# A two-layer hybrid decoder trunk: where the RG-LRU branch stands in a step, and where its gate weights lie

## The chip, the cores and the metric

The kernel runs on all 8 cores of one Trainium2 chip. Each core computes one batch element of four (core number modulo 4), so that every element is computed twice and the cores never talk to each other. The metric is the device time in microseconds of the slowest core. All times below are of that kind or are read from the trace of that core.

## The reference, cut to what matters

```
for l in range(2):                                    # DEPTH
    h = rms_norm(x) * (1 + scale) + shift             # x: (4, 4096, 1024)
    u = h @ w_in[l]                                   # 1024 -> 5120
    rg_x, rg_z, ml_x, ml_o, ml_z = split(u)           # 1024 columns each
    # RG-LRU branch
    xc = causal_conv4(rg_x)
    r = sigmoid(block_diag(xc, w_a) + b_a)            # 8 blocks of 128 x 128
    i = sigmoid(block_diag(xc, w_x) + b_x)
    a = exp(-8 r softplus(-lam)); v = sqrt(1 - a*a) * (i * xc)
    y_rg = scan(h_t = a_t h_{t-1} + v_t) * silu(rg_z)
    # mLSTM branch
    xm = silu(causal_conv4(ml_x))
    q, k, v = block_diag(xm, w_q), block_diag(xm, w_k), block_diag(ml_x, w_v)
    cell = chunkwise_mlstm(q, k, v, gates)            # 4 heads, chunks of 128 tokens, one state per head
    y_ml = head_rms_norm(sigmoid(ml_o) * cell) * silu(ml_z)
    x = x + gate * (concat(y_rg, y_ml) @ w_out[l])    # 2048 -> 1024
out = rms_norm(x)
```

## The kernel before, in words

Activations are kept transposed: 128 partitions hold 128 features, the free dimension holds time. The 4096 tokens of a core are cut into 16 tiles of T = 256 tokens; each tile goes through layer 0 and layer 1, which gives 32 steps (`sidx`). A feature vector of 1024 is 8 chunks `c` of 128 partitions x 256 columns.

**Weights** do not stay in SBUF. Per step eight "pieces" are streamed from HBM into a ring of three slots (`ring`, line 118 on): pieces 0 to 4 are the five 1024-column parts of `w_in` (rg_x, rg_z, ml_x, ml_o, ml_z), piece 5 holds all small matrices (w_a, w_x of the RG-LRU; w_q, w_k, w_v, w_if of the mLSTM; 15 DMAs), pieces 6 and 7 are the two halves of `w_out`. `load_piece` issues them on the POOL queue, `release` frees a slot once its piece's last use has been emitted and at once issues the next piece in ORDER (0, 1, 2, 5, 3, 4, 6, 7); the issue itself waits on POOL until TensorE has really finished with the slot.

**Order of work.** There is no scheduler: each engine executes its instructions in the order in which this Python program emits them, and waits in that order. A step is:

1. normalise x into `hb`;
2. `win_chunk(0, c)` for 8 chunks (8 matmuls of 256 columns each into one of three rotating PSUM banks `psg`), each followed by an ACT copy into `rgx`; release piece 0;
3. `win_chunk(1, c)` with `sigmoid_from` (three ACT passes Exp, Ln, Exp, each on the result of the one before) and a DVE multiply into `zsr`; release piece 1;
4. `win_chunk(2, c)` with an ACT copy into `mlx`; release piece 2;
5. the mLSTM convolution as four matmuls with diagonal matrices (`diag_build` makes them on ACT and DVE, `conv_mm` applies them), SiLU, q, k, v, the gates;
6. the long stage: the mLSTM cell of 2 chunks x 4 heads, written as a list `ml_sched` of 32 pieces (for each of 8 iterations: A1 and B1 on TensorE, A2 and B2 on the others), is emitted three pieces at a time (`ml_emit(per_gap)`), and between them stand one stage of the RG-LRU branch (two batches `bt` of four chunks, seven places each for something between) and one `fill_pair()`, which takes two chunks of piece 3 or 4 through matmuls and sigmoid, pass by pass in pairs. ml_sched's rest, the remaining fills and release of piece 5 come last;
7. POOL multiplies the cell by `sgo`, ACT squares it, per-head norm into `yT[8:16]`;
8. the output projection (16 matmuls for each of 8 chunks), residual, and for layer 1 the final norm and the store.

The RG-LRU stages are: diagonals (ACT 8, DVE 8 operations); convolution into `bX` (ACT 4); cast `xcb` (DVE 4), then 8 gate matmuls, each read by an ACT Exp into `bR` or `bI`; Ln and Exp of both (ACT 8, two chunks each); `bA` and `bM` (ACT 8) with a DVE multiply; Ln and Exp of `bM` (ACT 4); DVE multiply and four scans (line 756); copy of the last column into `rgh` on ACT and multiply by `zsr` into `yT` on DVE.

In the cell, iteration i needs the PSUM bank `psND`, which is read last by the DVE multiply `cell<-psND,rec` of iteration i-1.

Of the kernel before, what the change touches and what calls it, by code (L numbers as in the profile page):

```python
# [109 lines left out]
def build_nc(nt=NT, nl=NL, dbg=None):  # L110
# [18 lines left out]
    with contextlib.ExitStack() as es:  # L129
# [14 lines left out]
        rstd = SB("rstd", [128, T], F32)  # L144
        rstd_b = Buf("rstd")
        lnr = SB("lnr", [128, T], F32)
        lnr_b = Buf("lnr")
# [203 lines left out]
        def load_piece(si, l, piece):  # L351
# [6 lines left out]
            elif piece == 5:  # L358
                fw.dma("pool", key, r[:, 0:1024].rearrange("p (h e) -> p h e", h=8),
                       w_a_d[l].rearrange("h d e -> d h e"), reads=[xl_b], writes=[ring_b[si]])  # L360
                fw.dma("pool", key, r[:, 1024:2048].rearrange("p (h e) -> p h e", h=8),
                       w_x_d[l].rearrange("h d e -> d h e"), writes=[])
# [50 lines left out]

        try:
# [4 lines left out]
          for sidx, (ti, l) in enumerate(steps):  # L419
# [57 lines left out]
              for c in range(8):  # L477
                  pb, pbb = win_chunk(1, c)
                  s = c % 2
                  sz = tmp[s][1]  # L480
                  sigmoid_from(sz[:], pb[:, 0:T], [pbb], tmp_b[s][1])
                  TT("dve", zsr[:, c, :], pb[:, 0:T], sz[:], ALU.mult, [pbb, tmp_b[s][1]], [zsr_b[c]])
              release(sidx, 1)
              for c in range(8):
                  pb, pbb = win_chunk(2, c)
                  CP("act", mlx[:, c, 4:4 + T], pb[:, 0:T], [pbb], [mlx_b[c]])
              CP("pool", halo_ml[l][:], mlx[:, :, T + 1:T + 4], mlx_b, [halo_ml_b[l]])
              release(sidx, 2)

              sw, swb = get_small()  # L490
              w_a3 = sw[:, 0:1024].rearrange("p (h e) -> p h e", h=8)
              w_x3 = sw[:, 1024:2048].rearrange("p (h e) -> p h e", h=8)
              w_q4 = sw[:, 2048:4096].rearrange("p (h dc e) -> p h dc e", h=4, dc=2)
              w_k4 = sw[:, 4096:6144].rearrange("p (h dc e) -> p h dc e", h=4, dc=2)
              w_v4 = sw[:, 6144:8192].rearrange("p (h dc e) -> p h dc e", h=4, dc=2)
              w_if3 = sw[:, 8192:8384].rearrange("p (kc g) -> p kc g", kc=24)

# [170 lines left out]
              fill_pos = [0]  # L668

              def fill_pair():  # L670
                  k = fill_pos[0]
                  if k >= 8:
                      return
                  fill_pos[0] += 1
                  piece = 3 if k < 4 else 4
                  c0 = (k % 4) * 2
                  banks = []
                  for c in (c0, c0 + 1):
                      banks.append(win_chunk(piece, c))
                  outs = []  # L680
                  for ii, c in enumerate((c0, c0 + 1)):
                      pb, pbb = banks[ii]
                      if piece == 3:
                          o_, ob_ = sgo[:, c, :], sgo_b[c]
                      else:
                          o_, ob_ = tmp[ii][1][:], tmp_b[ii][1]
                      outs.append((o_, ob_))
                      ACT(o_, pb[:, 0:T], AF.Exp, [pbb], [ob_], scale=-1.0)
                  for (o_, ob_) in outs:
                      ACT(o_, o_, AF.Ln, [ob_], [ob_], bias=1.0)  # L690
                  for (o_, ob_) in outs:
                      ACT(o_, o_, AF.Exp, [ob_], [ob_], scale=-1.0)
                  if piece == 4:
                      for ii, c in enumerate((c0, c0 + 1)):
                          pb, pbb = banks[ii]
                          TT("dve", zsm[:, c, :], pb[:, 0:T], outs[ii][0], ALU.mult, [pbb, outs[ii][1]], [zsm_b[c]])
                  if k == 3:
                      release(sidx, 3)
                  if k == 7:
                      release(sidx, 4)  # L700
# [2 lines left out]
              for bt in range(2):
                  cs = [bt * NB + ci for ci in range(NB)]
                  for ci, c in enumerate(cs):
                      diag_build(ci, c, O_RCW)
                  ml_emit(per_gap)
# [1 line left out]
                  for ci, c in enumerate(cs):
                      pb, pbb = conv_mm(ci, c, rgx, rgx_b)  # L710
                      ACT(bX[:, ci, :], pb[:, 0:T], AF.Identity, [pbb, par_b], [bX_b[ci]], bias=pcol(l, O_RCB)[:, c:c + 1])
                  ml_emit(per_gap)
                  fill_pair()
                  for ci, c in enumerate(cs):
                      CP("dve", xcb[:, ci, :], bX[:, ci, :], [bX_b[ci]], [xcb_b[ci]])
                  gb = []
                  for ci, c in enumerate(cs):
                      pr, prb = gen_bank()
                      MM(pr[:, 0:T], w_a3[:, c, :], xcb[:, ci, :], True, True, [swb, xcb_b[ci]], [prb])
                      ACT(bR[:, ci, :], pr[:, 0:T], AF.Exp, [prb, par_b], [bR_b[ci]], scale=-1.0, bias=dv[:, l, c:c + 1])  # L720
                      pi_, pib = gen_bank()
                      MM(pi_[:, 0:T], w_x3[:, c, :], xcb[:, ci, :], True, True, [swb, xcb_b[ci]], [pib])
                      ACT(bI[:, ci, :], pi_[:, 0:T], AF.Exp, [pib, par_b], [bI_b[ci]], scale=-1.0, bias=dv[:, l, 8 + c:9 + c])
                  ml_emit(per_gap)
                  fill_pair()
                  for hf in range(2):
                      sl = slice(2 * hf, 2 * hf + 2)
                      ACT(bR[:, sl, :], bR[:, sl, :], AF.Ln, bR_b[sl], bR_b[sl], bias=1.0)
                      ACT(bI[:, sl, :], bI[:, sl, :], AF.Ln, bI_b[sl], bI_b[sl], bias=1.0)
                  for hf in range(2):  # L730
                      sl = slice(2 * hf, 2 * hf + 2)
                      ACT(bR[:, sl, :], bR[:, sl, :], AF.Exp, bR_b[sl], bR_b[sl], scale=-1.0)
                      ACT(bI[:, sl, :], bI[:, sl, :], AF.Exp, bI_b[sl], bI_b[sl], scale=-1.0)
                  ml_emit(per_gap)
                  fill_pair()
                  for ci, c in enumerate(cs):
                      ACT(bA[:, ci, :], bR[:, ci, :], AF.Exp, [bR_b[ci], par_b], [bA_b[ci]], scale=dv[:, l, 24 + c:25 + c])
                      ACT(bM[:, ci, :], bR[:, ci, :], AF.Exp, [bR_b[ci], par_b], [bM_b[ci]], scale=dv[:, l, 32 + c:33 + c])
                  for hf in range(2):
                      sl = slice(2 * hf, 2 * hf + 2)  # L740
                      TT("dve", bI[:, sl, :], bI[:, sl, :], bX[:, sl, :], ALU.mult, bI_b[sl] + bX_b[sl], bI_b[sl])
                  ml_emit(per_gap)
                  fill_pair()
                  for hf in range(2):
                      sl = slice(2 * hf, 2 * hf + 2)
                      ACT(bM[:, sl, :], bM[:, sl, :], AF.Ln, bM_b[sl], bM_b[sl], scale=-1.0, bias=1.0)
                  for hf in range(2):
                      sl = slice(2 * hf, 2 * hf + 2)
                      ACT(bM[:, sl, :], bM[:, sl, :], AF.Exp, bM_b[sl], bM_b[sl], scale=0.5)
                  ml_emit(per_gap)  # L750
                  fill_pair()
                  for hf in range(2):
                      sl = slice(2 * hf, 2 * hf + 2)
# [139 lines left out]
```

How the kernel before makes its waits and increments, by code:

```python
    def _wait(self, e, key, val):  # L48
        if self.seen[e].get(key, 0) >= val:
            return
        self.eng[e].wait_ge(self.sems[key], val)
        self.seen[e][key] = val
# [16 lines left out]
    def op(self, e, ins_fn, reads=(), writes=(), signal=True):  # L69
        xr = [b for b in reads if b.excl]
        if xr:
            reads = [b for b in reads if not b.excl]
            writes = list(writes) + xr
        self.deps(e, reads, writes)
        ins = ins_fn(self.eng[e])
        n = self.cnt[e] + 1
        if signal:
            ins.then_inc(self.sems[e], 1)
            self.cnt[e] = n
        for b in writes:
            b.lw = (e, n)
            b.rd = {}
        for b in reads:
            if b.rd.get(e, 0) < n:
                b.rd[e] = n
        return ins
# [1 line left out]
    def dma(self, q, key, out, in_, reads=(), writes=()):  # L88
        if key not in self.sems:
            self.sems[key] = self.nc.alloc_semaphore("d_" + key)
            self.cnt[key] = 0
        self.deps(q, reads, writes)
        ins = self.eng[q].dma_start(out=out, in_=in_)
        v = self.cnt[key] + 16
        ins.then_inc(self.sems[key], 16)
        self.cnt[key] = v
        for b in writes:
            b.lw = (key, v)
            b.rd = {}
        for b in reads:
            if not b.norec:
                b.rd[key] = v
        return ins
```

## Time and profile before

| | us |
|---|---|
| median of 2 runs | 6556.22 (6542.25 to 6570.19) |
| the profiled execution | 6578.64 |
| its span on the slowest core (core 3) | 6577.6 |
| spans of the 8 cores | 6492.8 to 6577.6 |
| PE matmul busy | 3996.2 (61%) |
| ACT busy | 3212.5 (49%) |
| DVE busy | 2711.4 (41%) |
| POOL busy | 1173.2 (18%) |

Mean granted TensorE clock by core is 0.720 to 0.738. DMA moved 603.41 MB at a mean of 92 GB/s. PE is TensorE's matmuls, ACT is ScalarE, DVE is VectorE, POOL is GpSimd, SP is the queue that loads x and stores the output. No engine is near a full share: the shares are an average over the eight parts of a step, which have different limits, and the work in each part is a chain over several engines that all execute in order. Times in the text are microseconds from the start of the span. The step that is read closely is one of layer 1, from about 3181 to 3395.

### The profile page before, as it was taken

How to read it: one execution, taken by the hardware profiler on the slowest of the kernel's cores; microseconds unless marked ns; L12 is line 12 of the kernel's file. 1: busy time of each engine (PE TensorE's matmuls, PEld its weight loads, DVE VectorE, ACT ScalarE, POOL GpSimd, SP SyncE). 2: the span in 40 equal slices, each digit the busy share in tenths (PEclk: the TensorE clock that was granted, in tenths of full speed). 3: DMA queues.
4: the chain of work that ended last, by engine and by line, in shares of the span. 5: the costliest groups of instructions: out<-in, count | busy, mean ns of one | idle time of the engine just before them, and what ended most of it. 6: DMA issues, size and time to landing. Idle time of an engine off the chain costs nothing.

```text
span 6577.6 us, 93200 instructions; the slowest of 8 cores (6492.8 to 6577.6 us)
## 1 busy us (share of the span) xinstructions
PE 3996.2 (61%) x26496; PEld 2759.5 (42%) x26496; DVE 2711.4 (41%) x6899; ACT 3212.5 (49%) x8678; POOL 1173.2 (18%) x1876
## 2 busy tenths in 40 slices
PE   8665655655556665666656566665666655666565
PEld 8443433434334443444434344443343433444343
DVE  0334443344444344443444434344443434434444
ACT  0454445545455454454545455454554545545454
POOL 0111211111122111111212121111221211211121
PEclk9876777777778677666667767676676767667766
DMA  5667446566366566455664465663565654555743
GB/s 164 87 95 110 71 76 101 89 103 97 65 96 97 91 96 99 73 86 91 95 112 75 72 102 87 103 103 66 89 96 87 101 90 74 95 91 90 116 75 61
DMA packets 549729, 603.41 MB, mean 92 GB/s; under 512 B 176240, under 2 KB 307568, under 8 KB 549232
## 3 DMA queue, kind: packets, MB, share of 16 engines
q0 software_dynamic: 502784, 538.49, 53.1%
q1 hardware_dynamic: 46448, 58.95, 3.2%
q8 instruction: 231, 3.78, 0.2%
q14 instruction: 266, 2.18, 0.1%
HBM read 1119.06 MB, written 16.78 MB: 173 GB/s over the span
## 4 chain that ended last, share of the span: by engine, by line
PE 42%; issue 18%; ACT 18%; DVE 13%; DMA 7%; ACTq 1%; DVEq 0%; POOL 0%; SPq 0%; POOLq 0%
PE psg L287 33%; PE psM L287 4%; DMA ring<-w_in 4%; ACT tmp L265 4%; PE psND L287 3%; DMA xT_sb<-xT 3%; ACT bM L265 2%; ACT bX L265 2%; DVE tmp L276 2%; ACT dg L265 2%; DVE C L276 2%; ACT bR L265 1%; DVE yT L268 1%; DVE cell L268 1%; ACT sq L265 1%
## 5 line engine op out<-in xcount | busy, mean ns | idle before, releaser
L287 PE MATMUL psg<-hb,ring 128*128 128x256 bf16 x10240 | 1589.1, 319 | 217.9 <-ACT hb L265 119.2
L287 PEld LDWEIGHTS psg<-hb,ring 128*128 128x128 bf16 x10240 | 1148.7, 114 | 631.5 <-issue 356.1
L287 PE MATMUL psg<-yT,ring 128*128 128x256 bf16 x4096 | 632.4, 314 | 112.2 <-DVE yT L268 107.8
L287 PEld LDWEIGHTS psg<-yT,ring 128*128 128x128 bf16 x4096 | 453.0, 111 | 272.1 <-issue 171.8
L287 PE MATMUL psND<-pT,vx 128*128 128x128 bf16 x512 | 138.5, 277 | 642.9 <-DVE cell L268 638.9
L265 ACT ACTIVATE tmp<-psg 128x256 f32<-128x256 f32 x640 | 236.7, 376 | 566.7 <-PE psg L287 560.5
L265 ACT ACTIVATE tmp<-tmp 128x256 f32<-128x256 f32 x1152 | 436.7, 414 | 109.9 <-DVE yT L268 55.7
L272 DVE TENSOR_SCALAR kw<-psVK,wst 128x256 bf16<-128x256 f32 x256 | 123.5, 483 | 823.2 <-ACT vx L280 810.4
L93 POOL DMA_DIRECT2D ring<-w_in x160 | 148.1, 926 | 1714.8 <-DMA xT_sb<-xT 915.2
L265 ACT ACTIVATE sq<-xT_sb 128x256 bf16<-128x256 f32 x256 | 96.0, 410 | 631.8 <-DMA xT_sb<-xT 361.1
L268 DVE TENSOR_TENSOR zsr<-psg,tmp 128x256 f32<-128x256 f32 x256 | 108.8, 425 | 594.1 <-ACT tmp L265 594.1
L287 PEld LDWEIGHTS psND<-pT,vx 128*128 128x128 bf16 x512 | 62.5, 122 | 685.7 <-issue 683.0
L272 DVE TENSOR_SCALAR dg<-ident,pv_sb 128x128 bf16<-128x128 bf16 x1024 | 206.1, 254 | 330.2 <-ACT dg L265 327.4
L287 PE MATMUL psg<-mlx,dg 128*128 128x256 bf16 x1024 | 201.6, 369 | 216.2 <-DVE dg L272 152.9
L265 ACT ACTIVATE sgo<-psg 128x256 f32<-128x256 f32 x256 | 98.3, 384 | 473.2 <-PE psg L287 473.2
L93 POOL DMA_DIRECT2D ring<-w_out x64 | 61.0, 953 | 1485.2 <-PE psg L287 1485.2
L265 ACT ACTIVATE dg<-ident,pv_sb 128x128 bf16<-128x128 bf16 x1024 | 311.8, 388 | 0.0
L287 PE MATMUL psM<-sq,inv 128*128 128x256 bf16 x384 | 117.2, 324 | 281.6 <-ACT sq L265 281.1
L287 PE MATMUL psg<-mxc,ring 128*128 128x256 bf16 x1024 | 218.2, 378 | 110.7 <-ACT qkv L280 80.2
L287 PE MATMUL psg<-sq,inv 128*128 128x256 bf16 x256 | 59.7, 414 | 363.8 <-ACT sq L265 363.8
L268 POOL TENSOR_TENSOR qs<-qkv,eb 128x256 bf16<-128x256 bf16 x256 | 176.4, 689 | 497.2 <-PE psND L287 290.9
L265 ACT ACTIVATE sq<-cell 128x256 bf16<-128x256 f32 (+1 forms) x160 | 114.4, 715 | 296.6 <-DVE cell L276 287.1
(127 smaller groups left out, 8328.6 us busy)
## 6 DMA issues: line engine op xcount, KB each, us to landing
ring<-w_in POOLq DMA_DIRECT2D x160, 2048.0 KB, 19.5
ring<-w_out POOLq DMA_DIRECT2D x64, 2048.0 KB, 14.1
ring<-w_ada SPq DMA_DIRECT2D x12, 2048.0 KB, 10.5
xT_sb<-xT SPq DMA_DIRECT2D x32, 512.0 KB, 6.2
ring<-ml_w_q POOLq DMA_DIRECT2D x128, 128.0 KB, 9.8
ring<-ml_w_k POOLq DMA_DIRECT2D x128, 128.0 KB, 9.8
ring<-ml_w_v POOLq DMA_DIRECT2D x128, 128.0 KB, 9.8
oT<-cell SPq DMA_DIRECT2D x16, 1024.0 KB, 6.6
```

The source lines that it names most:

```text
L93: ins = self.eng[q].dma_start(out=out, in_=in_)
L265: return fw.op("act", lambda e: e.activation(out=out, in_=in_, func=func, **kw_), reads, writes)
L268: return fw.op(eng, lambda e: e.tensor_tensor(out=out, in0=in0, in1=in1, op=op), reads, writes)
L272: return fw.op(eng, lambda e: e.tensor_scalar(out=out, in0=in0, scalar1=s1, scalar2=None, op0=op0), reads, writes)
L276: return fw.op("dve", lambda e: e.scalar_tensor_tensor(out=out, in0=in0, scalar=scalar, in1=in1, op0=op0, op1=op1), reads, writes)
L287: return fw.op("pe", lambda e: e.matmul(out, lhsT=lhsT, rhs=rhs, start=start, stop=stop), reads, writes, signal=signal)
```

## The change: what it does

The weights w_a and w_x (2048 columns) leave piece 5 and get a buffer of their own, `rgw`, filled by two DMAs on the POOL queue (`load_rgw`): once before the first step, and then, within each step, for the layer of the next one. To make room in SBUF, `rstd` and `lnr` become names for two of the `tmp` tiles. The three loops over pieces 1, 2 and the fills of pieces 3 and 4 become 32 tasks (8 each, in the order rgz, mlx, mlo, mlz), emitted two at a time between the stages of the RG-LRU branch, which now directly follows part 2 of the step. The mLSTM convolution, q, k, v come after all of that, and the cell's 32 pieces are emitted one after the other with nothing between. Sigmoids are no longer taken in pairs. ORDER is unchanged.

```
+        rgw = SB("rgw", [128, 2048], BF16)
+        rstd, rstd_b = tmp[0][2], tmp_b[0][2]
+        lnr, lnr_b = tmp[1][2], tmp_b[1][2]
...
             elif piece == 5:
-                (the two DMAs of w_a and w_x)
...
+        def load_rgw(l_):
+            fw.dma("pool", "rgw", rgw[:, 0:1024].rearrange("p (h e) -> p h e", h=8),
+                   w_a_d[l_].rearrange("h d e -> d h e"), writes=[rgw_b])
+            fw.dma("pool", "rgw", rgw[:, 1024:2048].rearrange("p (h e) -> p h e", h=8),
+                   w_x_d[l_].rearrange("h d e -> d h e"), writes=[])
+            rgw_b.lw = ("rgw", fw.cnt["rgw"])
...
+        load_rgw(steps[0][1])
...
+              def rg_gen(bt):
+                  (the RG-LRU stages of one batch, word for word as they
+                   stood between ml_emit and fill_pair, with a yield where
+                   those two stood: 7 yields; MM reads rgw_b, not swb)
...
+              def t_rgz(c):
+                  pb, pbb = win_chunk(1, c)
+                  s_ = c % 2
+                  sz = tmp[s_][1]
+                  sigmoid_from(sz[:], pb[:, 0:T], [pbb], tmp_b[s_][1])
+                  TT("dve", zsr[:, c, :], pb[:, 0:T], sz[:], ALU.mult, [pbb, tmp_b[s_][1]], [zsr_b[c]])
+                  if c == 7:
+                      release(sidx, 1)
+
+              def t_mlx(c):
+                  pb, pbb = win_chunk(2, c)
+                  CP("act", mlx[:, c, 4:4 + T], pb[:, 0:T], [pbb], [mlx_b[c]])
+                  if c == 7:
+                      CP("pool", halo_ml[l][:], mlx[:, :, T + 1:T + 4], mlx_b, [halo_ml_b[l]])
+                      release(sidx, 2)
+
+              def t_mlo(c):
+                  pb, pbb = win_chunk(3, c)
+                  sigmoid_from(sgo[:, c, :], pb[:, 0:T], [pbb], sgo_b[c])
+                  if c == 7:
+                      release(sidx, 3)
+
+              def t_mlz(c):
+                  (as t_rgz, with piece 4, zsm and release(sidx, 4))
+
+              wtasks = [(f_, c) for f_ in (t_rgz, t_mlx, t_mlo, t_mlz) for c in range(8)]
...
+              w_emit(2)
+              for bt in range(2):
+                  for _ in rg_gen(bt):
+                      w_emit(2)
+                  w_emit(2)
+              w_emit(len(wtasks))
+              if sidx + 1 < len(steps):
+                  load_rgw(steps[sidx + 1][1])
+
+              sw, swb = get_small()
...
-              def fill_pair(): ...
-              per_gap = max(1, (len(ml_sched) + 13) // 14)
-              for bt in range(2): (RG-LRU stages, ml_emit(per_gap), fill_pair())
               ml_emit(len(ml_sched))
-              while fill_pos[0] < 8:
-                  fill_pair()
               release(sidx, 5)
```

## Rows read from the trace of the kernel before

**Rows 1.** The page's chain that ended last: share of the span by engine.
```profile
PE 42%; issue 18%; ACT 18%; DVE 13%; DMA 7%; ACTq 1%; DVEq 0%; POOL 0%; SPq 0%; POOLq 0%
```
**Rows 2.** Windows: length, busy (x instructions) of PE, PEld, DVE, ACT, POOL, then PEclk, DMA, GB/s.
```profile
3196.10:3215.50 19.40, 17.93 (x128) 13.23 (x128) 3.40 (x8) 11.79 (x34) 12.69 (x17) 0.81 1.35 199
3245.30:3338.10 92.80, 53.89 (x332) 36.22 (x332) 43.46 (x117) 51.52 (x148) 16.92 (x29) 0.66 0.36 62
```
**Rows 3.** Timeline of POOL over two steps: start, length, operation, [idle before, releaser].
```profile
3049.97 1.41 POOL L273 TENSOR_SCALAR lftri<-tri_sb,nlf 128x128 f32<-128x128 f32 x4 [25.76 <-ACT nlf L265]
...
3144.28 2.17 POOL L268 TENSOR_TENSOR cell<-cell,sgo 128x256 f32<-128x256 f32 x2 [3.01 <-DVE cell L268]
...
3196.28 0.20 POOL L281 COPY halo_rg<-rgx 128x24 bf16<-128x24 bf16 x1 [14.29 <-ACT rgx L280]
...
3243.79 1.41 POOL L273 TENSOR_SCALAR lftri<-tri_sb,nlf 128x128 f32<-128x128 f32 x4 [26.61 <-ACT nlf L265]
...
3338.28 2.17 POOL L268 TENSOR_TENSOR cell<-cell,sgo 128x256 f32<-128x256 f32 x2 [3.02 <-DVE cell L268]
```
**Rows 4.** Timeline of ACT: sigmoids singly and in a pair, ends of the stages.
```profile
3197.55 0.38 ACT L265 ACTIVATE tmp<-psg 128x256 f32<-128x256 f32 x1 [1.40 <-PE psg L287]
...
3198.86 0.37 ACT L265 ACTIVATE tmp<-psg 128x256 f32<-128x256 f32 x1
...
3215.48 2.44 ACT L265 ACTIVATE dg<-ident,pv_sb 128x128 bf16<-128x128 bf16 x8
...
3305.53 1.32 ACT L265 ACTIVATE tmp<-tmp 128x256 f32<-128x256 f32 x4
...
3344.75 1.91 ACT L265 ACTIVATE sq<-cell 128x2048 bf16<-128x2048 f32 x1 [0.28 <-issue]
```
**Rows 5.** Timeline of ACT: the RG-LRU stages of the first batch.
```profile
3256.20 1.78 ACT L265 ACTIVATE bX<-psg,pv_sb 128x256 f32<-128x256 f32 x4
...
3262.30 0.47 ACT L265 ACTIVATE bR<-psg,dv 128x256 f32<-128x256 f32 x1 [0.68 <-PE psg L287]
...
3264.82 0.52 ACT L265 ACTIVATE bI<-psg,dv 128x256 f32<-128x256 f32 x1
...
3270.95 0.62 ACT L265 ACTIVATE bR<-bR 128x512 f32<-128x512 f32 x1
...
3274.59 0.62 ACT L265 ACTIVATE bI<-bI 128x512 f32<-128x512 f32 x1
...
3283.91 0.50 ACT L265 ACTIVATE bA<-bR,dv 128x256 f32<-128x256 f32 x1
```
**Rows 6.** Timeline of DVE: the last cell iteration and the scans.
```profile
3333.30 0.41 DVE L268 TENSOR_TENSOR cell<-psND,rec 128x256 f32<-128x256 f32 x1
...
3335.58 0.75 DVE L276 SCALAR_TENSOR_TENSOR C<-C,dec,psC 128x512 f32<-128x512 f32 x1 [1.87 <-PE psC L287]
...
3337.72 0.41 DVE L268 TENSOR_TENSOR cell<-psND,rec 128x256 f32<-128x256 f32 x1
...
3341.52 2.67 DVE L756 TENSOR_TENSOR_SCAN bM<-bA,rgh,bI 128x256 f32<-128x256 f32 x4
```
**Rows 7.** Timeline of PE: two pairs of w_in chunks, and one B1.
```profile
3258.01 1.91 PE L287 MATMUL psg<-hb,ring 128*128 128x256 bf16 x16
...
3292.51 0.24 PE L287 MATMUL psND<-pT,vx 128*128 128x128 bf16 x1
...
3293.17 0.42 PE L287 MATMUL psC<-vx,kw 128*128 128x256 bf16 x2
...
3301.53 3.62 PE L287 MATMUL psg<-hb,ring 128*128 128x256 bf16 x16
```
**Rows 8.** The page's DMA issues (KB each, median us to landing) and a costliest group.
```profile
L93 POOL DMA_DIRECT2D ring<-w_in x160 | 148.1, 926 | 1714.8 <-DMA xT_sb<-xT 915.2
...
ring<-w_in POOLq DMA_DIRECT2D x160, 2048.0 KB, 19.5
ring<-w_out POOLq DMA_DIRECT2D x64, 2048.0 KB, 14.1
```

More of the change, by code:

```diff
@@ L143, in build_nc @@
         hb_b = [Buf("hb%d" % c) for c in range(8)]
[L144 to L147, printed above, removed]
+        rgw = SB("rgw", [128, 2048], BF16)
+        rgw_b = Buf("rgw")
         rgx = SB("rgx", [128, 8, 4 + T], BF16)
@@ L358, in load_piece @@
             elif piece == 5:
[L359 to L362, printed above, removed]
+                first = True
                 for wi, wd in enumerate((w_q_d, w_k_d, w_v_d)):
@@ L366, in load_piece @@
                         fw.dma("pool", key, r[:, o:o + 512].rearrange("p (dc e) -> p dc e", dc=2),
-                               wd[l, h].rearrange("(dc p) e -> p dc e", p=128), writes=[])
+                               wd[l, h].rearrange("(dc p) e -> p dc e", p=128),
+                               reads=([xl_b] if first else []), writes=([ring_b[si]] if first else []))
+                        first = False
                 fw.dma("pool", key, r[:, 8192:8384].rearrange("p (kc g) -> p kc g", kc=24),
@@ L476, in build_nc @@
                   dump([(cell[:], rgx[:, :, 4:4 + T], rgx_b)])
[L477 to L496, printed above, removed]
+              w_a3 = rgw[:, 0:1024].rearrange("p (h e) -> p h e", h=8)
+              w_x3 = rgw[:, 1024:2048].rearrange("p (h e) -> p h e", h=8)
               def diag_build(ci, c, wcol_off):
@@ new lines, in t_mlo @@
+              def t_mlo(c):
[4 more added lines that the diff above has]
+              def t_mlz(c):
+                  pb, pbb = win_chunk(4, c)
+                  s_ = c % 2
+                  sz = tmp[s_][1]
+                  sigmoid_from(sz[:], pb[:, 0:T], [pbb], tmp_b[s_][1])
+                  TT("dve", zsm[:, c, :], pb[:, 0:T], sz[:], ALU.mult, [pbb, tmp_b[s_][1]], [zsm_b[c]])
+                  if c == 7:
+                      release(sidx, 4)
@@ new lines, in build_nc, with w_emit @@
+              wtasks = [(f_, c) for f_ in (t_rgz, t_mlx, t_mlo, t_mlz) for c in range(8)]
+              wpos = [0]
+              def w_emit(n):
+                  for _ in range(n):
+                      if wpos[0] < len(wtasks):
+                          f_, c_ = wtasks[wpos[0]]
+                          wpos[0] += 1
+                          f_(c_)
+              w_emit(2)
[3 more added lines that the diff above has]
+                  w_emit(2)
@@ L514, in build_nc @@
+              w_emit(len(wtasks))
+              if sidx + 1 < len(steps):
+                  load_rgw(steps[sidx + 1][1])
+              sw, swb = get_small()
+              w_q4 = sw[:, 2048:4096].rearrange("p (h dc e) -> p h dc e", h=4, dc=2)
+              w_k4 = sw[:, 4096:6144].rearrange("p (h dc e) -> p h dc e", h=4, dc=2)
+              w_v4 = sw[:, 6144:8192].rearrange("p (h dc e) -> p h dc e", h=4, dc=2)
+              w_if3 = sw[:, 8192:8384].rearrange("p (kc g) -> p kc g", kc=24)
               for bt in range(2):
@@ L666, in ml_emit @@
                           ml_pos[0] += 1
[L668 to L700, printed above, removed]
@@ L702, in build_nc @@
-              per_gap = max(1, (len(ml_sched) + 13) // 14)
[L703 to L707, printed above, removed]
-                  fill_pair()
[L709 to L753, printed above, removed]
-                      TT("dve", bI[:, sl, :], bI[:, sl, :], bM[:, sl, :], ALU.mult, bI_b[sl] + bM_b[sl], bI_b[sl])
-                  for ci, c in enumerate(cs):
-                      fw.op("dve", lambda e: e.tensor_tensor_scan(out=bM[:, ci, :], data0=bA[:, ci, :], data1=bI[:, ci, :],
-                                                                  initial=rgh[l][:, c:c + 1], op0=ALU.mult, op1=ALU.add),
-                            [bA_b[ci], bI_b[ci], rgh_b[l][c]], [bM_b[ci]])
-                  ml_emit(per_gap)
-                  fill_pair()
-                  for ci, c in enumerate(cs):
-                      CP("act", rgh[l][:, c:c + 1], bM[:, ci, T - 1:T], [bM_b[ci]], [rgh_b[l][c]])
-                      TT("dve", yT[:, c, :], bM[:, ci, :], zsr[:, c, :], ALU.mult, [bM_b[ci], zsr_b[c]], [yT_b[c]])
```

54 lines of the change are left out of this document (53 added, 1 removed).

## The prediction

> **What bounds the kernel now.** I read the page's chain of waits first: 42% of it is TensorE, but 18% issue, 18% ACT and 13% DVE [rows 1]. No engine is the bound everywhere, so the price of this change has to be read stage by stage. The POOL timeline then gives the rhythm. From the first `lftri` of a step to the last cell multiply there are 94.3 us in a layer-0 step (3144.28 - 3049.97) and 94.5 us in the layer-1 step after it (3338.28 - 3243.79) [rows 3]. The pattern is regular, and what one step shows can be multiplied by 32.
>
> Two windows of the layer-1 step matter [rows 2]. In the first, 19.4 us long, TensorE is busy for 17.9: pieces 1 and 2 run almost at TensorE's own pace. In the second, 92.8 us, nothing is full: TensorE 53.9, ACT 51.5, DVE 43.5, at a granted clock of 0.66. There the cell, the RG-LRU and the fills are interleaved, and each in-order queue makes one chain wait for another. The change takes the second window apart: the cell is left alone, everything else goes to the first window. Two new lengths are therefore to be found: **S1**, from the last `rgx` copy (3196.2, where POOL's halo copy starts [rows 3]) to the start of the mLSTM diagonals (3215.48 [rows 4]), now 19.3 us; and **S3**, from the end of the gates (about 3245.3, the window's start) to the ACT square of the cell (3344.75 [rows 4]), now 99.4 us. Together 118.7. What lies between and after them keeps its instructions.
>
> **S3 after: the cell alone.** The last iteration in the trace has no neighbour: its `cell` multiply starts 4.42 us after that of the iteration before (3337.72 - 3333.30 [rows 6]). In that time DVE first waits 1.87 us for TensorE's B1, then does its own 2.5. The other work of an iteration fits beside it: A1 runs while DVE works, A2 while B1 runs. So the cell's pitch is 4.42 us. Its B1 was at the slow level; a B1 at the fast one takes 1.08 us from its first matmul to the end of psC (3293.17 + 0.42 - 3292.51 [rows 7]), about 0.55 less than the 1.63 that are left of those 1.87 after two hand-overs, so the pitch would be 3.87. The start: `lftri`, its matmul, A1 twice, B1 and B2 put the end of the first cell multiply about 9.5 us after 3245.3 (my estimate, B2's 2.5 and B1's 1.6 in it). Seven more iterations add 30.9 at the slow pitch. The second chunk's preparation takes TensorE half a microsecond longer than the slack: 0.5. Then POOL's last two multiplies, 2.2 with their hand-over [rows 3]. S3 = 43.1 at the slow pitch, 39.1 at the fast one. The 4.3 us in which the square now waits behind the second batch's scans (3340.45 to 3344.75) are gone in both. With half of the iterations at each level, as the 0.66 of the window suggests (half way between 0.5 and the 0.81 of the dense window [rows 2]), S3 = 41.1.
>
> **S1 after: ACT in order.** ACT gets all RG-LRU stages, 24 sigmoids and 8 copies. Neighbouring ACT operations overlap by some 0.10, so I count starts. One batch: 8 diagonals 2.3 [rows 4]; 4 `bX` 1.7; 8 gate Exps at 0.36 (3262.30 to 3264.82 is seven) 2.9; 8 Ln and Exp at 0.52, 4.2; 8 `bA`, `bM` at 0.40, 3.2; 4 more at 0.52, 2.1; `rgh` 0.4 [rows 5]. That is 16.7, twice 33.4. A sigmoid taken singly costs 1.31 (3198.86 - 3197.55 [rows 4]): 24 cost 31.4. Eight copies at 0.28 are 2.2. **ACT's floor is 67.0 us.** Of it 6 us are new: in a fill pair the four later passes took 1.32 [rows 4], which with the two first ones makes 1.8 a pair; 2.6 is what two single sigmoids need, 0.8 more for each of the 8 pairs of pieces 3 and 4.
>
> On top of the floor come waits, found by walking the order through with three PSUM banks. First chunk: 1.3. Convolution of batch 0 and the chunk behind it (bank turnaround): 1.1. In batch 0 the `xcb` cast stands on DVE behind two `zsr` multiplies that wait for the sigmoids: 1.3. The chunk after the gates: 0.6; the same two places in batch 1: 1.1. The `rgh` copies wait for the scans (2.7 us and the multiplies before them [rows 6]) with only two tasks between: 2.1 in each batch, 4.2. DVE comes late to the mLSTM diagonals: 0.4. **Piece 3**: today it is not needed before the fills; now task 16 wants it. Its slot comes free after task 7, some 20 us into S1; 0.9 for the issue and 14.1 to 19.5 to land (the medians of w_out, mostly alone, and w_in, mostly in twos [rows 8]) put it at 35 to 41. ACT is held by the scans until 36. I take the lower end, since piece 5's load has ended by then: 0.5; the upper end adds 6. Piece 4 has some 18 us until it is wanted, so nothing. Waits: 10.5. TensorE's chunks are below ACT's 1.31 at the fast level (1.91 for two) and above at the slow one (3.62 for two [rows 7]); in seven places ACT waits for such a chunk, so the slow level throughout adds 4.6, and I take half, 2.3. S1 = 67.0 + 10.5 + 2.3 = 79.8.
>
> Of TensorE's clock the rows show both levels within this one stage: 16 matmuls in 1.91 us and in 3.62, that is 2.4 and 1.2 GHz [rows 7]. The Trainium skill, "TensorE: Matmul & The Clock Gate", Part 1, says that the half rate is the default and that only sustained activity lifts it. By that rule alone, with idle stretches in S1 and S3 both, everything would be slow, and S1 + S3 would be 82.1 + 43.1. The trace shows neither this nor the opposite for a stage with these gaps.
>
> **The rest.** The two `rgw` DMAs leave POOL's queue behind piece 0's release and go behind the tasks; at 0.93 each for an issue [rows 8] piece 3 can go out no sooner for it, since it waits for task 7 anyway. POOL is idle behind the tasks, and a whole step lies before `rgw` is read. Should that cover fail, 1.9 a step. `rstd` and `lnr` as `tmp` tiles add waits only on reads that are over by then: 0. Piece 6 goes out after task 23, piece 7 after task 31, both before the mLSTM convolution, and have that and all of S3: 0. Piece 0 of the next step goes out as late as before relative to the projection: 0.
>
> **Sum.** S1 + S3 = 79.8 + 41.1 = 120.9 against 118.7: +2.2 us a step, some 70 in 32 steps. The change moves 60 us a step into one stage and takes 58 out of the other. The sum stands against an execution of 6578.6; on the median, 22 lower, it gives 6626. Because one term is at its lower end (piece 3, 0 to +6 a step) I put the forecast a little higher, **6640**.
>
> **The rivals.**
> A. *Piece 3 is late* and the clock slow. It takes 19.5 to land, ACT stands idle at task 16, S1 is 88. For it: w_in's own median, and an S1 that begins with piece 5 on the way; against it: by then only one piece travels. Late piece alone: +8.2 a step, 6820. Slow clock alone, S1 82.1 and S3 43.1: +6.5, 6764. It costs from 15 us of landing upwards, and passes 2% from 17.
> B. *Faster.* The cell alone keeps TensorE dense enough: pitch 3.87, S3 39.1; and in S1 the 10.5 us of waits are absorbed, S1 = 68 to 77.5. For it: at the slow level B1's 1.6 and A1's 1.1 (two matmuls of 128 and four of 256 columns at 0.226 for 256 [rows 7], my estimate) are 61% of the pitch, and no gap is longer than 2 us, while today's window has 58% with longer ones; against it: the waits come from order, not from chance. With the fast level in both and the waits as walked: -2.1 a step, 6489. With half of the waits gone too: -7, 6330. It passes 2% from -4.1 a step.
> C. *The cell does not come down to its pitch*, because ACT's or POOL's share in an iteration is late. The one row of an iteration without neighbours has no A1 and A2 of a later iteration in it either, so 4.42 is a bound from below at the slow level. At 5.0, S3 is 47: +8 a step, 6812. Against it: DVE's first 1.87 us of the pitch are idle [rows 6], and A2's three operations (under 0.5 each, my estimate from DVE's 256-column rows [rows 6]) fit into them.
> D. *The change does not do what it says*: if S1 were bound by TensorE, the interleaving would hide nothing. 32 chunks at 1.8 are 58, still under ACT's 67. I give it nothing.
>
> **How the numbers follow.** A measurement of this kernel tells about 2% from no change, 131 us: 6425 to 6687. Forecast (+0 to +4 a step, 6556 to 6684) 0.45; A 0.25; C 0.10; B 0.20, most of it below 6425, since absorbed waits soon pass the 4.1. Faster 0.15 (of B). Within 2% 0.49: the forecast 0.40, B 0.05, A and C 0.04 at their lower ends. Slower 0.36: A and C 0.31, and 0.05 of the forecast, whose upper edge is near 2%. The range takes A's and C's prices and B's as walked: 6450 to 6830; a tenth is left out at each end.
>
> **What would show it.** In a layer-1 step: the ACT square should start some 41 us after the end of the gates, with `cell` multiplies 3.9 to 4.4 apart (a pitch over 5 is C). S1 should last 78 to 82 with ACT busy four fifths of it; a wait of TensorE or of ACT's `sgo` for `ring<-w_in` of more than 1 us is A, and its length the error. The granted clock of both stages tells the clock term. The forecast is wrong if S1 falls under 72 or passes 88.

## The result, and the profile after

The changed kernel takes 6826.5 us (median of 11 runs, 6798.0 to 6858.9) against 6556.2 of before: a ratio of 1.0449 (95% interval 1.0407 to 1.0491). It is **slower by 4.5%**. I had forecast 6640, with a range to 6830. The profiled execution's span is 6808.7 on the slowest core, which is core 2 now; all eight lie between 6772.0 and 6808.7. (Where a median and a ratio below do not fit each other, some executions had the cores of one die at a lower clock; the ratios leave these out, the medians do not.)

The page's chain of waits first, by engine and by its first lines:

```profile
PE 33%; ACT 20%; issue 17%; DMA 15%; DVE 11%; POOL 2%; ACTq 1%; DVEq 0%; SPq 0%; POOLq 0%
PE psg L287 24%; DMA ring<-w_in 13%; ACT tmp L265 6%; PE psND L287 4%; PE psM L287 4%; ACT sgo L265 3%; ACT dg L265 3%; DMA xT_sb<-xT 3%; ACT bM L265 2%; DVE cell L268 1%; DVE tmp L276 1%; ACT bX L265 1%; ACT bR L265 1%; PE psC L287 1%; POOL lftri L273 1%
```

Against [rows 1] TensorE's share fell by 9 points, and DMA's rose by 8: `ring<-w_in` alone is 13%. The chain now runs through the loads of pieces far more often.

To place the time I cut every step of both traces at the same events: the `halo_rg<-rgx` copy on POOL, the first mLSTM diagonal on ACT, the Exp `nlf<-gsb` on ACT, the square `sq<-cell` of 2048 columns on ACT, and the next `halo_rg` copy. Means over the 32 steps (31 for the last stage), in us:

| stage | before | after | difference |
|---|---|---|---|
| S1: chunks of pieces 1, 2 (after: all tasks and the RG-LRU) | 18.96 | 83.16 | +64.2 |
| S2: mLSTM convolution, q, k, v | 27.39 | 28.45 | +1.1 |
| S3: cell (before: with fills and RG-LRU) | 99.92 | 43.50 | -56.4 |
| R: norms, output projection, x | 53.47 | 51.78 | -1.7 |
| step | 199.74 | 206.89 | +7.2 |

32 x 7.15 is 229; the spans differ by 231. The medians differ by 270, or 8.4 a step: the profiled execution of before lies 22 above its median, that of after 17 below its own, so the table is some 1.2 us a step short of the medians. The stage that is read closely is that of the layer-1 step from 3306.7 on, core 2. Its windows are S1, then S2 with the gates, then the rest of the cell stage, with the columns of [rows 2]:

```profile
3306.70:3391.30 84.60, 50.91 (x304) 33.74 (x304) 23.45 (x59) 63.73 (x170) 15.52 (x21) 0.78 0.81 120
3391.30:3421.80 30.50, 18.07 (x132) 10.34 (x133) 16.47 (x49) 16.58 (x46) 1.41 (x4) 0.72 0.53 83
3421.80:3462.90 41.10, 21.50 (x156) 13.91 (x156) 29.63 (x73) 6.42 (x20) 16.24 (x29) 0.62 0.27 49
```

In S1 ACT is busy 63.7 of 84.6 us, in the cell stage 6.4 of 41.1. ACT's load has become uneven, as the change intends; the unoccupied 21 us of S1 are what has to be found. POOL's and ACT's timelines around task 16, the first chunk of piece 3, and the end of the stages:

```profile
3306.87 0.20 POOL L281 COPY halo_rg<-rgx 128x24 bf16<-128x24 bf16 x1 [14.23 <-ACT rgx L280]
...
3330.69 0.88 POOL L93 DMA_DIRECT2D ring<-w_in  x1 [13.38 <-PE psg L287]
...
3344.50 0.87 POOL L93 DMA_DIRECT2D ring<-w_in  x1 [0.38 <-issue]
```

```profile
3345.44 0.19 ACT L280 COPY rgh<-bM 128x1 f32<-128x1 f32 x1 [0.45 <-DVE bM L549]
3348.77 0.38 ACT L265 ACTIVATE sgo<-psg 128x256 f32<-128x256 f32 x1 [3.14 <-PE psg L287]
...
3391.29 2.44 ACT L265 ACTIVATE dg<-ident,pv_sb 128x128 bf16<-128x128 bf16 x8
...
3462.88 1.91 ACT L265 ACTIVATE sq<-cell 128x2048 bf16<-128x2048 f32 x1 [4.48 <-POOL cell L268]
```

Piece 3's issue goes out at 3330.69, and TensorE's next matmul after that idle time starts at 3346.81, released by the DMA (timeline of PE):

```profile
3326.57 5.08 PE L287 MATMUL psg<-hb,ring 128*128 128x256 bf16 x32
...
3346.81 5.19 PE L287 MATMUL psg<-hb,ring 128*128 128x256 bf16 x32 [3.49 <-DMA ring<-w_in]
...
3375.76 3.57 PE L287 MATMUL psg<-hb,ring 128*128 128x256 bf16 x16 [5.24 <-DVE zsm L268]
```

So ACT, the engine whose time makes S1, stood still for 3.1 us in front of the first `sgo` sigmoid. This step is one of the worse ones: over the 32 steps the mean is 2.1. Piece 3 is issued 24.5 us after S1's begin and lands 15.2 later (means). Over the whole trace TensorE waited 122.5 us in 52 places for `ring<-w_in`, before 32.7 in 19. Of the 52, 25 places with 75.1 us are this one, 2.3 us a step; the other 27, with 47.4 us, are at the first chunk of S1 and wait for piece 1. In the cell, the `cell` multiplies on DVE (compare [rows 6]) are 4.42 us apart where TensorE runs at its slow level (its two `psC` matmuls take 0.59 us there), and 3.81 where it runs at the fast one (0.38), both within this one stage:

```profile
3443.13 0.41 DVE L268 TENSOR_TENSOR cell<-psND,rec 128x256 f32<-128x256 f32 x1
...
3446.94 0.41 DVE L268 TENSOR_TENSOR cell<-psND,rec 128x256 f32<-128x256 f32 x1
...
3449.22 0.75 DVE L276 SCALAR_TENSOR_TENSOR C<-C,dec,psC 128x512 f32<-128x512 f32 x1 [1.02 <-PE psC L287]
...
3451.36 0.41 DVE L268 TENSOR_TENSOR cell<-psND,rec 128x256 f32<-128x256 f32 x1
```

The median of that distance over the trace is 4.42 (44 of 224 round to 3.8); before, with neighbours, it was 12.1.

### The profile page after: what moved, and what is told of

It is laid out like the page before. It is cut to its first block, busy times and chain, and to the rows that moved or that the text cites. A ratio compares the mean times of both kernels' runs of the same rounds, so it can differ in the third digit from the quotient of the medians.

```text
span 6808.7 us, 94705 instructions; the slowest of 8 cores (6772.0 to 6808.7 us)
## 1 busy us (share of the span) xinstructions
PE 4085.2 (60%) x26496; PEld 2756.9 (40%) x26496; DVE 2711.4 (40%) x6899; ACT 3329.4 (49%) x8678; POOL 1146.7 (17%) x1876
## 4 chain that ended last, share of the span: by engine, by line
PE 33%; ACT 20%; issue 17%; DMA 15%; DVE 11%; POOL 2%; ACTq 1%; DVEq 0%; SPq 0%; POOLq 0%
PE psg L287 24%; DMA ring<-w_in 13%; ACT tmp L265 6%; PE psND L287 4%; PE psM L287 4%; ACT sgo L265 3%; ACT dg L265 3%; DMA xT_sb<-xT 3%; ACT bM L265 2%; DVE cell L268 1%; DVE tmp L276 1%; ACT bX L265 1%; ACT bR L265 1%; PE psC L287 1%; POOL lftri L273 1%
## 5 line engine op out<-in xcount | busy, mean ns | idle before, releaser
L287 PE MATMUL psg<-hb,ring 128*128 128x256 bf16 x10240 | 1622.9, 325 | 699.2 <-DVE zsm L268 275.6
L287 PE MATMUL psg<-yT,ring 128*128 128x256 bf16 x4096 | 594.9, 303 | 105.4 <-DVE yT L268 101.3
L265 ACT ACTIVATE tmp<-tmp 128x256 f32<-128x256 f32 x1200 | 499.6, 416 | 163.7 <-DVE yT L268 55.5
L287 PEld LDWEIGHTS psg<-yT,ring 128*128 128x128 bf16 x4096 | 435.9, 107 | 249.0 <-issue 167.5
L287 PE MATMUL psg<-mlx,dg 128*128 128x256 bf16 x1024 | 224.4, 411 | 345.3 <-DVE dg L272 345.3
L268 DVE TENSOR_TENSOR zsm<-psg,tmp 128x256 f32<-128x256 f32 x256 | 105.0, 421 | 762.5 <-ACT tmp L265 761.3
L265 ACT ACTIVATE rec<-psND 128x128 f32<-128x128 f32 x256 | 71.1, 278 | 586.1 <-PE psND L287 583.7
L287 PE MATMUL psg<-rgx,dg 128*128 128x256 bf16 x1024 | 184.2, 319 | 223.3 <-DVE zsr L268 92.2
L287 PEld LDWEIGHTS psg<-mlx,dg 128*128 128x128 bf16 x1024 | 141.4, 143 | 426.9 <-issue 369.6
```

The source lines that it names most:

```text
L265: return fw.op("act", lambda e: e.activation(out=out, in_=in_, func=func, **kw_), reads, writes)
L268: return fw.op(eng, lambda e: e.tensor_tensor(out=out, in0=in0, in1=in1, op=op), reads, writes)
L287: return fw.op("pe", lambda e: e.matmul(out, lhsT=lhsT, rhs=rhs, start=start, stop=stop), reads, writes, signal=signal)
```

## The experiments

All ratios are to the kernel before, run beside it on the same chip. Stage means are made as in the table above, from each run's own trace.

**1. Pieces in another order.**

```
-        ORDER = [0, 1, 2, 5, 3, 4, 6, 7]
+        ORDER = [0, 1, 2, 3, 4, 5, 6, 7]
```

> The changed kernel, with the pieces asked for in the order 0, 1, 2, 3, 4, 5, 6, 7, so that piece 3 is loaded into piece 0's slot and the small matrices, not needed before the mLSTM convolution, come after pieces 3 and 4. Theory (the wait for piece 3 stands on the path): the 3.1 us in which ACT waited at the first mlo task go, S1 falls from 83.2 to about 80, some 3 us a step, so 6730 (6700 to 6760) against 6826. Rival (ACT's order alone makes S1, and a piece that comes early only moves the wait to the next place): within 20 us of 6826.

Measured 6736.4, ratio 1.0260 (1.0203 to 1.0317). S1 fell from 83.2 to 81.0. The line of releasers of the matmuls that read the ring, of the changed kernel and of this one:

```profile
  DMA ring<-w_in: 122.5, 52
```
```profile
  DMA ring<-w_in: 17.9, 10
```

The waits at task 16 are gone, those at the first chunk fell from 47.4 to 17.9, and 90 us went with them by the medians (76 by the stage means, 1.9 points by the ratios): a third of the loss. The theory holds in place and in total. Of the 3.1 us a step that the theory expected from S1, S1 gave 2.1, and some of that belongs to piece 1; why piece 1 lands sooner here (15.1 us after its issue, against 17.0) was not tried.

**2. The dedicated buffer alone.** The kernel before, with `rgw`, `load_rgw` and the shared `rstd` and `lnr`, and nothing moved:

```
+              if sidx + 1 < len(steps):
+                  load_rgw(steps[sidx + 1][1])
               release(sidx, 5)
```

> The kernel before, with the first half of the change alone: w_a and w_x in a buffer of their own, rstd and lnr as tmp tiles, and all work in its old order. Theory (the buffer is free, the reordering makes the whole difference): within 0.5% of before, 6525 to 6590. Rival (the two DMAs at another place, or the shared tiles, add a wait): slower by 2 us a step, 6620 or more.

Measured 6583.0, ratio 1.0008 (0.9969 to 1.0047). The buffer costs nothing that can be told from zero; the whole loss is in the order of work.

**3. Sigmoids in pairs.** A task takes two chunks and goes over them pass by pass, as `fill_pair` did; tasks of piece 2 stay as they were, two to a place. Abridged:

```
-                  sigmoid_from(sz[:], pb[:, 0:T], [pbb], tmp_b[s_][1])
+                  for both chunks: ACT Exp; for both: ACT Ln; for both: ACT Exp
+                  for both: TT("dve", z[:, c, :], ...)
```

> The changed kernel, but with the sigmoids of pieces 1, 3 and 4 taken in pairs (Exp, Exp, Ln, Ln, Exp, Exp), as the fills were before. Theory (S1 is ACT's in-order time): 12 pairs at 1.8 in place of 2.6 us save 9.4 us a step on ACT, less what the bank turnaround takes back, so 7 to 9 a step, 6540 to 6600. Rival (S1 is set by TensorE and the piece loads, ACT's idle time would only grow): under 3 us a step, above 6730.

Measured 6694.4, ratio 1.0209 (1.0131 to 1.0286): 132 us less than the changed kernel (2.4 points by the ratios), about half of what I had expected. S1 is 78.6, 4.5 less, not 9.4. ACT's waits in S1 rose from 15.1 to 19.7 us a step (the 0.09 us between dependent passes not counted), which is the part that was taken back. ACT's timeline at the start of S1 shows where:

```profile
3263.35 0.37 ACT L280 CAST rgx<-psg 128x256 bf16<-128x256 f32 x1 [0.68 <-PE psg L287]
3267.15 0.38 ACT L265 ACTIVATE tmp<-psg 128x256 f32<-128x256 f32 x1 [3.42 <-PE psg L287]
3268.20 0.39 ACT L265 ACTIVATE tmp<-psg 128x256 f32<-128x256 f32 x1 [0.67 <-PE psg L287]
3268.48 1.32 ACT L265 ACTIVATE tmp<-tmp 128x256 f32<-128x256 f32 x4
...
3278.47 0.39 ACT L265 ACTIVATE tmp<-psg 128x256 f32<-128x256 f32 x1 [1.19 <-PE psg L287]
3279.52 0.39 ACT L265 ACTIVATE tmp<-psg 128x256 f32<-128x256 f32 x1 [0.67 <-PE psg L287]
```

A pair holds two of the three banks until its multiplies are through, and ACT waits for the second chunk before it can go on to Ln. TensorE's wait for `ring<-w_in` is 130.5 us here, 73.0 of it at task 16 and 57.4 at the first chunk; the 3.42 us in front of the first `tmp` above hold such a wait.

**4. Fills back into the cell.** Pieces 3 and 4 go between the cell's pieces again, as pairs; the RG-LRU stays in front, with single tasks of pieces 1 and 2 between its stages. Abridged:

```
+              for _ in range(8):
+                  ml_emit(4)
+                  fill_pair()
               ml_emit(len(ml_sched))
```

> The changed kernel, but pieces 3 and 4 go back between the pieces of the cell as pairs (4 cell pieces, one pair, eight times); the RG-LRU stages stand between single tasks of pieces 1 and 2. Theory (ACT fills S1 and is nearly idle in S3, so work that is moved into S3 costs less there than it frees): S1 46 of floor and 8 of waits, 54; S3 about 60, since a pair adds under 2 us to each iteration; sum with S2 142 against 155, 13 us a step, 6410. Rival (the cell's chain pays for each pair in full, its pitch grows by TensorE's 3 us and the wait for ACT's sigmoid): S3 75, 6870.

Measured 7635.1, ratio 1.1634 (1.1572 to 1.1697), far off and on the rival's side. S1 is 61.5 and S3 91.0. The `cell` multiplies on DVE:

```profile
3339.69 0.41 DVE L268 TENSOR_TENSOR cell<-psND,rec 128x256 f32<-128x256 f32 x1
...
3349.73 0.41 DVE L268 TENSOR_TENSOR cell<-psND,rec 128x256 f32<-128x256 f32 x1
...
3391.28 0.41 DVE L268 TENSOR_TENSOR cell<-psND,rec 128x256 f32<-128x256 f32 x1
...
3395.70 0.41 DVE L268 TENSOR_TENSOR cell<-psND,rec 128x256 f32<-128x256 f32 x1
```

10.0 with one pair in an iteration, 4.4 without one: each pair is paid for in full. But the more telling number is 91.0 itself. Before, fills **and** RG-LRU stood beside the cell, and the stage took 99.9. Taking the RG-LRU out of it gave back 9 us; in front, on the same evidence, it costs 61.5 - 19.0 = 42.5.

**5. RG-LRU back into the cell.** All 32 tasks stand at the start of the step, pieces 0 to 7 in order, and the RG-LRU stages stand between the cell's pieces.

```
+              for bt in range(2):
+                  for _ in rg_gen(bt):
+                      ml_emit(3)
               ml_emit(len(ml_sched))
```

> The changed kernel with the other half moved back: all 32 tasks stand together at the start of the step with nothing between, pieces in the order 0 to 7, and the RG-LRU stages stand between the cell's pieces (three at a time), without fills there. In the run before this one the cell stage with fills and no RG-LRU took 91.0 us, only 9 less than with both, so the RG-LRU cost next to nothing there. Theory (fills are dear beside the cell and cheap in front, the RG-LRU the reverse): S1 41, S2 28, S3 66 to 74, sum 135 to 143 against 146.3 of before, 6220 to 6460. Rival (the RG-LRU was cheap only because the fills had opened gaps; its 33 us of ACT now add to the cell in full and the scans more): S3 80 or more, S1 41, sum 149, 6640.

Measured 6642.1, ratio 1.0172 (1.0131 to 1.0212): S1 45.1, S2 27.3, S3 76.9. The rival's mechanism: its 80 was too high, my 74 too low. Beside the bare cell the RG-LRU costs 76.9 - 43.5 = 33.4 us, as much as its ACT time (33.4 by my count), against 9 where fills are there too. S1 came out above both forecasts' 41: with nothing between the tasks TensorE waits there for `ring<-w_in`, 5.9 us a step. The distances of DVE's `cell` multiplies show the stages one by one:

```profile
3341.17 0.41 DVE L268 TENSOR_TENSOR cell<-psND,rec 128x256 f32<-128x256 f32 x1
...
3345.87 0.41 DVE L268 TENSOR_TENSOR cell<-psND,rec 128x256 f32<-128x256 f32 x1
3351.00 0.41 DVE L268 TENSOR_TENSOR cell<-psND,rec 128x256 f32<-128x256 f32 x1
3361.19 0.41 DVE L268 TENSOR_TENSOR cell<-psND,rec 128x256 f32<-128x256 f32 x1
```

**6. Order and pairs together.**

> The changed kernel with both edits, pieces in the order 0 to 7 and paired sigmoids. Theory (the wait for piece 3 and the single sigmoids are two separate prices, both paid in S1): the gains add, 90 and 132, so 6605 (6580 to 6630), S1 about 75. Rival (pairs bring task 16 forward, so that part of their gain was eaten by piece 3; with the order mended more comes out): 6560 or less, S1 under 74.

Measured 6533.4, ratio 1.0010 (0.9973 to 1.0047); S1 73.7. In S1 the gains help each other: 2.1 and 4.5 us alone, 9.5 together. By the medians it is 90 and 132 us alone, 293 together; by the ratios 1.9 and 2.4 points against 4.4, which is no more than a sum. The rival's numbers are right, its mechanism is shown only in part. The first `sgo` sigmoid starts 41.5 us into S1 in the changed kernel, 38.5 with the order, 40.5 with the pairs and 36.8 with both: pairs bring task 16 forward by 1.0 us with piece 3 late and by 1.7 with it in time (waits for `ring<-w_in` are 7.9 us now). The other 2.1 of the 2.9 us arise behind task 16, and their cause is open. These two edits take back the whole loss of the change. Whether the kernel before would gain from the other order of pieces was not tried; its waits for `ring<-w_in`, 32.7 us in all, leave little to gain.

**7. Two waits of the walk taken out.** The kernel of experiment 6. The `xcb` casts move up, behind each `bX`, and the place behind each batch is dropped for one more ahead of the `rgh` copies of batch 0. Abridged:

```
                       ACT(bX[:, ci, :], ...)
+                      CP("dve", xcb[:, ci, :], bX[:, ci, :], [bX_b[ci]], [xcb_b[ci]])
                   yield
...
                   (scans)
                   yield
+                  if bt == 0:
+                      yield
```

> The kernel with order and pairs, and two waits of the walk taken out: each xcb cast is emitted right behind its bX, ahead of the next tasks' multiplies, and in batch 0 one more pair of chunks stands before the rgh copies. Theory (these waits are as I walked them, 1.3 and 1.2 us): 2.5 us a step less than with order and pairs alone, some 80 us, near 6525. Rival (the next in-order wait takes their place): within 20 us of it.

Measured 6475.5, ratio 0.9899 (0.9834 to 0.9963). TensorE's wait for `xcb` (87.0 us with order and pairs) is gone from its list, ACT's wait for the scans fell from 54.2 to 26.6. S1 on the slowest core is 72.5, 1.1 less and not 2.5; over all eight cores it fell by 1.6, and on cores 0 to 3 by 2.2. The ratio is 1.1 points lower, 73 us, where the theory had 80. So the waits were sized about right; a part of them moved to the bank turnaround (TensorE's waits for `zsr` rose from 154.7 to 209.7).

**8. The kernel before with one pairing.** Only the sigmoids of piece 1 are taken in pairs.

> The kernel before with one edit: the sigmoids of piece 1 are taken in pairs. In S1 of before ACT's single sigmoids (1.31) are longer than TensorE's chunk at the fast level (1.05), so pairs at 0.9 each would make TensorE the bound of these 8 chunks. Theory (pairing pays where ACT alone sets the pace): 8 x 0.25 = 2 us a step, 6490. Rival (a pair holds two of three PSUM banks until its multiplies are done, so that TensorE stands still meanwhile): no gain or a loss of up to 2 us a step, 6550 to 6620.

Measured 6628.9, ratio 1.0099 (1.0058 to 1.0140), slower, the rival's side: S1 21.6 in place of 19.0, and on the eight cores 19.6 to 21.6 in place of 17.9 to 19.0. TensorE's timeline:

```profile
3243.98 1.91 PE L287 MATMUL psg<-hb,ring 128*128 128x256 bf16 x16 [1.19 <-DVE zsr L268]
3247.08 1.91 PE L287 MATMUL psg<-hb,ring 128*128 128x256 bf16 x16 [1.20 <-DVE zsr L268]
```

A pair now has a pitch of 3.1 us with 1.2 of it idle, while two single ones take 2 x 1.29. Here one pair follows another directly, so that TensorE cannot refill the banks under other ACT work; in S1 of the changed kernel, where pairing helped, such work stands between the pairs. These two cases agree with that reading, and no run varies it alone. TensorE's waits for `ring<-w_in` in S1 also rose here, from 32.5 to 51.7 us, 0.6 of the 2.6 us a step.

**9. Fillers for the clock in the cell.** The kernel of experiment 7, and behind each B1 ten matmuls of constants into columns that nobody reads:

```
+                  for _d in range(10):
+                      MM(psM[:, 384:512], ones_b[:], inv1024[:], True, True, [const_b], [psM_b], signal=(_d == 9))
```

> The kernel with order, pairs and the two waits out, and in addition ten matmuls of 128 constant columns behind each B1, into columns of a PSUM bank that nobody reads; they fit into the gap in which TensorE waits for the cell multiply (about 1.1 of 1.3 us). Theory (the cell stage stood at 1.2 GHz because TensorE's gaps let it, and B1 is on the cell's chain): the granted clock of S3 rises from 0.6, the pitch falls from 4.42 to 3.9, S3 from 43.9 to 40, some 4 us a step, near 6350. Rival (the clock does not follow this filling, or the fillers delay A1): S3 44 or more, 6475 or slower.

Measured 6469.5, with too few comparable runs for a ratio (five executions, 6373.5 to 6488.9; the profiled one took 6391.5, that of experiment 7 6495.2). Its profile: `cell` multiplies 3.81 apart in the median, S3 41.7 against 43.9 (on the eight cores 41.7 to 41.9 against 43.9 to 44.6). DVE:

```profile
3228.99 0.41 DVE L268 TENSOR_TENSOR cell<-psND,rec 128x256 f32<-128x256 f32 x1
...
3232.80 0.41 DVE L268 TENSOR_TENSOR cell<-psND,rec 128x256 f32<-128x256 f32 x1
...
3254.43 0.41 DVE L268 TENSOR_TENSOR cell<-psND,rec 128x256 f32<-128x256 f32 x1
...
3258.85 0.41 DVE L268 TENSOR_TENSOR cell<-psND,rec 128x256 f32<-128x256 f32 x1
```

The first distance is 3.81, the last one, without an A1 beside it, still 4.42.

> The same kernel as the one with the ten filling matmuls behind each B1, measured in more rounds for its interval. In the run before, its profile had a pitch of 3.81 and S3 2.2 us under that without fillers. Theory (the slow level in S3 cost about 2.2 us a step): 6380 to 6400, a ratio to before near 0.975. Rival (part of that was the run): 6450.

Measured again 6501.1, ratio 0.9781 (0.9712 to 0.9850). S3 42.1. Over 12 steps from the ninth on, the mean granted clock of the cell stage is 0.74, against 0.60 in experiment 7. The effect is there (S3 1.8 to 2.2 us shorter in both). In the time it is 1.2 points, but the two intervals overlap, so I call the mechanism shown and the gain likely.

**10. Fillers in S1 as well**, 16 behind the pair after each ACT-only stage.

> The same, and 16 more filling matmuls (128 constant columns) behind the pair of chunks that follows each of the four ACT-only stages of a batch, where TensorE waits for a bank in any case. Theory (S1 holds a term for chunks at 1.2 GHz, 2.3 us a step by my forecast): granted clock of S1 up, S1 from 72.2 to 70, 70 us less than without these fillers. Rival (the fillers stand in the in-order queue ahead of the next chunks and diagonals and take back what the clock gives): S1 72 or more, the same time or slower.

Measured 6418.2, ratio **0.9755 (0.9706 to 0.9804)**, the lowest ratio of all, 2.4% under the kernel before. But S1 is 72.5 against 72.2 and 73.2 in the two runs with fillers in the cell alone, and the ratio's interval covers experiment 9's. The rival stands: the mean granted clock of S1 over the same 12 steps rose to 0.91, from 0.85 and 0.81 in those two, and the stage did not get measurably shorter. The forecast's clock term in S1, 2.3 us, is not confirmed by this.

## Why the prediction was wrong

It said +2.2 us a step and put the time at 6640. The traces say +7.2, the medians +8.4, and 6826.5 lies at the very edge of the range. Two terms of the sum failed: the wait for piece 3 in S1, put at 0.5 us where ACT stood still for 2.1, and the clock of S3, put half way between the levels (41.1 us) where the stage took 43.5. Term by term, against the table:

- **S3: right in mechanism, mis-sized by the clock.** The cell alone comes down to its own pitch, and I had two values, 43.1 with the slow level and 39.1 with the fast one, and took the middle. The saving of the slow one, 99.4 - 43.1 = 56.3, is what was measured: -56.4 (forecast -58.3). That it fits to 0.1 is partly luck: the mean granted clock of the stage was 0.64, above the slow level's 0.5, and where it was lower (0.55 to 0.58 on the eight cores of experiment 6) S3 took 44.3 to 44.9, so that 43.1 was too low for the slow level by more than 1 us. The two pitches, forecast as 4.42 and 3.87, were measured as 4.42 and 3.81. I had read the old window's 0.66 as a sign for the new one, which has other work. By the Trainium skill, "TensorE: Matmul & The Clock Gate", Part 1, the half rate is the default and activity must lift it; weighed in the prediction as "everything slow", it was borne out in neither stage: in S3 the time came out beside its 43.1, but the granted clock, 0.64, lay between the level of 0.5 and the 0.75 of my halfway mix, with both pitches in the rows; in S1 the granted clock was 0.78. Experiment 9 shows the price of the level: median pitch 4.42 and 3.81.
- **S1: the step that failed is the line on piece 3.** I forecast 79.8 (+60.5) and got 83.2 (+64.2). "I take the lower end" cost about half of the 3.4: 0.5 in the sum, 2.1 in the mean over the steps, 3.1 in the step that is shown. The landing was not the error: 3346.8 less 3330.7 is 16.1 with the issue in it, and I had 15.0. The slot came free late: the issue starts 24.0 us after S1's begin (24.5 in the mean) and not at some 20. Ahead of it stand the wait of the first chunk, the bank turnaround, and TensorE partly at the slow level (32 matmuls in 5.1 us, where the fast level makes 3.8); how much each adds was not measured. Rival A had named this place, with the landing as its cause. Experiment 1 shows the place. Its price, 2.4 us a step by the stage means and 2.8 by the medians, holds about 0.9 us for piece 1 at the first chunk, for which the sum had no term.
- **The other waits of S1** were 13.0 us in place of my 12.3 (in the mean ACT's idle times sum to 15.1, of which 2.1 are piece 3's; forecast 10.5 + 2.3 less 0.5). The floor of 67.0 was nearly right: 83.2 - 15.1 = 68.1. Walking an in-order queue from the rows got the stage to 4%.
- **S2** has no term of its own in the sum; the 0.4 for DVE's coming late to the diagonals stands among S1's waits, but falls behind the cut. S2 is +1.1. DVE reaches the mLSTM diagonals behind two `zsm` and four `yT` multiplies, and TensorE waits for it (timelines of DVE and PE). The stage's mean granted clock fell too, from 0.72 to 0.66; the two causes were not separated.

```profile
3391.02 0.73 DVE L268 TENSOR_TENSOR zsm<-psg,tmp 128x256 f32<-128x256 f32 x2
3391.67 1.43 DVE L268 TENSOR_TENSOR yT<-bM,zsr 128x256 bf16<-128x256 f32 x4
3393.00 1.39 DVE L272 TENSOR_SCALAR dg<-ident,pv_sb 128x128 bf16<-128x128 bf16 x8
```
```profile
3393.56 3.57 PE L287 MATMUL psg<-mlx,dg 128*128 128x256 bf16 x16 [5.53 <-DVE dg L272]
```

- **R** fell by 1.7, which I had at 0. x and the store land sooner (5.7 and 5.0 us in the page's DMA table against 6.2 and 6.6). Most of it does not come from the new order: in experiment 2, with the old order, R is 51.1 to 52.2 on the eight cores, after the change 50.8 to 51.9. In the profiled execution of before it is 52.5 to 53.5, and the stage's granted clock is lower there (0.69 to 0.70, against 0.71 to 0.73). So the table flatters the change here, and the forecast's 0 stands.
- **The buffer**: forecast 0, shown 0 by experiment 2.
- **Rival B** (faster) had no ground: neither the waits nor, but for 44 of 224 distances, the clock went its way. **C** and **D** did not occur.

Against the table the errors sum to 3.7 + 1.9 + 1.1 - 1.7 = 5.0, which is 7.2 - 2.2. The two terms with which the sum could have been bad (piece 3, the clock of S3) were taken at the favourable end or in the middle; with both at the other end the same working gives 85.8 + 43.1, +10.2 a step, so that the measured +7.2 to +8.4 lies between.

What the change loses is then plain. In the old cell stage, fills and RG-LRU filled each other's gaps: beside the cell alone the fills cost 47.5 (91.0 - 43.5), the RG-LRU 33.4, both together only 56.4. In front they hardly overlap: the fills alone cost 26 (experiment 5, 45.1 - 19.0, with the waits for late pieces in it), the RG-LRU alone 42.5 (experiment 4), both 64.2. The change took an arrangement in which some 24 of 81 us were hidden for one in which at most 5 of 69 are; each half of it alone is a loss too. It also added single sigmoids and a weight piece that comes late. With those two mended the new order is level with the old one (experiment 6), and with two more waits removed it is 1% ahead.

## What to carry to other kernels

When a stage is moved forward, ask for each weight piece not only how long its load takes but which earlier work frees its slot, and add every wait ahead of that work: the piece first needed should be the piece first asked for. Taking epilogues in pairs saves an in-order ACT engine the time between dependent passes, but holds two PSUM banks at once: here it paid where other ACT work lay between the pairs, and lost where TensorE stood still for the banks (1.2 us a pair). A stage mean over all steps and all cores tells more than the one step that is read closely: that step had 3.1 us of a wait whose mean is 2.1. And where a sum rests on a choice between two ends, give the sum at both bad ends as its own rival with a real chance.
